# Keeping the DeltaNet outputs in DRAM: one head loop, and the last head interleaved with the first half of the out-projection

**Profiler page.** The page is one execution under the profiler, slowest core; times in us unless marked ns, Lnnn a source line. Parts: engine busy times, 40 slices in busy tenths (PEclk is TensorE's granted clock), DMA queues, the critical chain, the costliest instruction groups (busy, mean ns, idle before and its releaser), DMA issues. The chain is left out here.

```text
span 2976.6 us, 52184 instructions
## 1 busy us (share of the span) xinstructions
PE 2801.0 (94%) x17261; PEld 2707.6 (91%) x17261; DVE 1859.3 (62%) x3028; ACT 1374.1 (46%) x2263; POOL 595.1 (20%) x752
## 2 busy tenths in 40 slices
PE   6889999999896999999999998989999999998797
PEld 6889999999895999999999998989999999997797
DVE  5778888888634466656656665336656665764333
ACT  2133333333335356555655655225555655565422
POOL 4122223222111012211211221001211221122011
PEclk9999999999997999999999999999999999998799
DMA  8766666666531421212211221441221211121042
GB/s 286 244 229 238 237 236 233 238 239 238 180 127 62 140 68 67 70 60 67 70 63 65 69 70 52 162 154 58 71 70 60 73 65 65 62 70 43 24 149 92
DMA packets 99601, 362.14 MB, mean 122 GB/s; under 512 B 12195, under 2 KB 14259, under 8 KB 98659
## 3 DMA queue, kind: packets, MB, share of 16 engines
q1 hardware_dynamic: 69408, 252.74, 24.8%
q0 software_dynamic: 22800, 92.00, 9.1%
q10 hardware_dynamic: 7344, 16.80, 1.6%
HBM read 345.76 MB, written 15.73 MB: 121 GB/s over the span
## 5 line engine op out<-in xcount | busy, mean ns | idle before, releaser
L448 PE MATMUL bank<-h_hi,w_hi 128*128 128x384 f32 x2576 | 962.4, 374 | 31.3 <-DVE h_lo L1148 14.0
L450 PE MATMUL bank<-h_hi,w_lo 128*128 128x384 f32 x2576 | 872.5, 339 | 0.0
L449 PE MATMUL bank<-h_lo,w_hi 128*128 128x384 f32 x2576 | 869.4, 337 | 0.0
L416 DVE TENSOR_TENSOR w_lo<-raw,w_hi 128x1024 fp32r<-128x1024 f32 x418 | 554.0, 1327 | 429.7 <-ACT w_hi L408 393.4
L408 ACT ACTIVATE w_hi<-raw 128x1024 fp32r<-128x1024 f32 x418 | 442.3, 1060 | 471.5 <-PE bank L450 429.5
L448 PEld LDWEIGHTS bank<-h_hi,w_hi 128*128 128x128 f32 x2576 | 491.2, 191 | 49.9 <-issue 32.6
L449 PEld LDWEIGHTS bank<-h_lo,w_hi 128*128 128x128 f32 x2576 | 491.8, 191 | 13.5 <-issue 7.2
L450 PEld LDWEIGHTS bank<-h_hi,w_lo 128*128 128x128 f32 x2576 | 487.8, 189 | 0.0
L1080 DVE SCALAR_TENSOR_TENSOR ada_terms<-raw_ada,cond_rows 128x1024 f32<-128x1024 f32 x256 | 314.5, 1228 | 11.9 <-DMA raw_ada<-in_late 7.4
L448 PE MATMUL bank<-y_hi,w_hi 128*128 128x384 f32 x768 | 263.3, 343 | 31.4 <-DVE y_lo L1208 22.0
L450 PE MATMUL bank<-y_hi,w_lo 128*128 128x384 f32 x768 | 262.1, 341 | 0.0
(11 more groups left out here) (225 smaller groups left out, 4352.0 us busy)
## 6 DMA issues: line engine op xcount, KB each, us to landing
raw<-in_stream SPq DMA_DIRECT2D x482, 512.0 KB, 3.4
raw_ada<-in_late POOLq DMA_DIRECT2D x128, 512.0 KB, 3.6
x_kept<-y POOLq DMA_DIRECT2D x2, 3072.0 KB, 9.8
y<-x_kept POOLq DMA_DIRECT2D x2, 3072.0 KB, 11.0
bias<-in_bias POOLq DMA_DIRECT2D x16, 256.0 KB, 2.9
S<-in_state ACTq DMA_DIRECT2D x16, 256.0 KB, 2.6
out_state_out<-s_out ACTq DMA_DIRECT2D x16, 256.0 KB, 2.3
y<-in_x ACTq DMA_DIRECT2D x1, 3072.0 KB, 20.3
```

Of the source, the lines that this page charges most:

```text
L416: nc.vector.tensor_tensor(w_lo[:, mk % SPLIT_SLOTS, :], raw[:, raw_n % RAW_SLOTS, :], w_hi[:, mk % SPLIT_SLOTS, :].bitcast(F32), ALU.subtr ...
L448: nc.tensor.matmul(bank[:, 0:T], w_hi[:, slot, w], hi[:, kt, :], start=kt == 0, stop=False)
L449: nc.tensor.matmul(bank[:, 0:T], w_hi[:, slot, w], lo[:, kt, :], start=False, stop=False)
L450: last = nc.tensor.matmul(bank[:, 0:T], w_lo[:, slot, w], hi[:, kt, :], start=False, stop=kt == KT - 1)
```

**Old kernel.**

| what | value |
|---|---|
| median of 3 runs | 2972.81 us (2969.71 to 2975.41) |
| the profiled execution | 2978.18 us, span 2976.6 us, mean granted TensorE clock 0.975 |
| TensorE matmul busy | 2801.0 us, 94% of the span |
| VectorE, ScalarE, GpSimd busy | 62%, 46%, 20% |
| HBM | 361.5 MB (345.76 read, 15.73 written), 121 GB/s over the span |
| load of x from x_kept (3 MB), issue to landing, median | 11.0 us |
| store of x to x_kept (3 MB), median | 9.8 us |

**Reference program.**

```python
def deltanet_mix(h, w_in, conv_w, a_log, dt_bias, norm_w, w_out, s0_fwd, s0_bwd):
    proj = h @ w_in
    qkv = silu(short_conv(proj[..., :DN_CONV_WIDTH], conv_w))
    z = proj[..., DN_CONV_WIDTH:DN_CONV_WIDTH + DN_VAL_WIDTH]
    ...
    o_f, s_f = chunk_gated_delta(qh, kh, vh, gh[:, 0], bh[:, 0], s0_fwd)
    o_b, s_b = chunk_gated_delta(rev(qh), rev(kh), rev(vh), rev(gh[:, 1]), rev(bh[:, 1]), s0_bwd)
    o = transpose(o_f + rev(o_b))
    o = rmsnorm(o, norm_w) * silu(z.reshape(B, T, DN_V_HEADS, DN_HEAD_DIM))
    out = o.reshape(B, T, DN_VAL_WIDTH) @ w_out        # 4096 x 2048
    return out, stack([s_f, s_b])
# in the trunk: x = x + gate * out, then the final rmsnorm
```

**Modification.** The gated outputs of each head now go to DRAM (y_kept), so one loop takes 14 heads; a 15th turn (dn1) stands outside it and also loads the first ten rows of y. The middle projection is gone, with one store and one load of x. In the loop the gate of a head (two rows of y) is first copied by GpSimd from rows 0 and 1 to rows 2 and 3, since the next head's gate is written into 0 and 1; the product is stored from there, and GpSimd waits for the store at the end of the turn. The last head's chain (dnE) is merged with the first 96 parts of the out-projection's first half, whose operand is split into h_hi and h_lo (five pieces, "psplit", the last two from rows loaded at the start of dnE). The other 160 parts of that half follow, and beside them the rows of the second half are loaded and split ("yload", "ysplit"). dn1 and dnE have no barrier, nor has outB on TensorE. The order of the weights in the stream is changed to match. The core of the diff:

```diff
+LOOP = 14
 CREDIT = 1000
...
+OUT_PARTS = [("part", k, f) for k in range(2 * KT) for f in range(FILL)]
+OUT_BESIDE = 96
+FIRST_ROWS = [(0, 4, 8), (4, 4, 12), (8, 2, 16), (10, 2, 2), (12, 4, 4)]
+SECOND_AT = {8: ("yload", 0), 10: ("yload", 1), 32: ("ysplit", 0), 40: ("yload", 2), 48: ("ysplit", 1), 56: ("yload", 3),
+             72: ("ysplit", 2), 88: ("ysplit", 3)}
+
+
+def last_plan():
+    plan = [("psplit", n) for n in range(len(FIRST_ROWS))] + merge(_chain, OUT_PARTS[:OUT_BESIDE])
+    for n, part in enumerate(OUT_PARTS[OUT_BESIDE:]):
+        plan += [SECOND_AT[n]] if n in SECOND_AT else []
+        plan += [part]
+    return plan
+
+
 DN_PLANS = {"dnP": DN_PARTS + [("squares",), ("gates",)], "dn0": DN_PLAN + [("gates",)], "dn1": DN_PLAN + [("gates",)],
-            "dnE": DN_CHAIN}
+            "dnE": last_plan()}
 
...
         for phase, turns, split, plain in (("ada", 1, 0, 16 * ADA_GROUPS), ("na", NA_HEADS, 8, 0), ("out0", KT // 2, 4, 0),
-                                           ("ba", 1, 2, 0), ("dnP", 1, 12, 0), ("dn0", GROUP, 12, 0),
-                                           ("outA", KT // 2, 4, 0), ("dn1", GROUP - 1, 12, 0), ("outB", KT // 2, 4, 0)):
+                                           ("ba", 1, 2, 0), ("dnP", 1, 12, 0), ("dn0", LOOP, 12, 0),
+                                           ("dn1", 1, 12, 0), ("dnE", 1, 2 * KT, 0), ("outB", KT // 2, 4, 0)):
             pos[phase] = (n0, m0, split + plain, split, t0, split // 2)
...
+            if phase == "dnE":
+                for n, (at, _, _) in enumerate(FIRST_ROWS):
+                    if k < 2 and k * HALF_K + part == at:
+                        wait_steps(pe, 0, ("dve", f"p_lo{n}"))
+                return
...
+            if phase in ("dn1", "dnE") or (phase, me) == ("outB", "pe"):
+                return
...
         PHASES = [("start", 1), ("ada", 1), ("na", NA_HEADS), ("ysplit0", 1), ("fetch0", 1), ("out0", KT // 2),
-                  ("norm1", 1), ("mod1", 1), ("ba", 1), ("keep0", 1), ("dnP", 1), ("dn0", GROUP),
-                  ("ysplitA", 1), ("fetchA", 1), ("outA", KT // 2), ("keep1", 1), ("dn1", GROUP - 1), ("dnE", 1), ("ysplitB", 1),
-                  ("fetchB", 1), ("outB", KT // 2), ("norm2", 1), ("final", 1)]
+                  ("norm1", 1), ("mod1", 1), ("ba", 1), ("keep0", 1), ("dnP", 1), ("dn0", LOOP),
+                  ("dn1", 1), ("dnE", 1), ("outB", KT // 2), ("norm2", 1), ("final", 1)]
...
+                    if what == "part" and phase != "dnE" and item[2] == FILL // 2 and arg == 10:
                         bank = tile_done(act, phase, turn, 4)
...
-                        act.wait_ge(s["x_out"], 32 if phase == "dn1" else 16)
-                        nc.scalar.activation(y_row(row), bank[:, 0:T], ACT.Silu).then_inc(s["evacuated"], 1)
+                        wait_steps(act, turn, ("pool", "gate_now"))
+                        nc.scalar.activation(y[:, 0, :], bank[:, 0:T], ACT.Silu).then_inc(s["evacuated"], 1)
+                    if what == "psplit":
+                        at, rows, row = FIRST_ROWS[arg]
+                        if arg == 0:
+                            tile_read(act, phase, turn, -1)
+                        act.wait_ge(s["first_in"], 16 if row >= 8 else 32)
+                        done("act", f"p_hi{arg}", nc.scalar.activation(h_hi[:, at:at + rows, :], y[:, row:row + rows, :], ACT.Copy))
+                    elif what == "ysplit":
+
+                        act.wait_ge(stage_in[arg % 2], 16 * (arg // 2 + 1))
+                        kt, rows = 4 * arg, 2 if arg == 3 else 4
+                        if arg == 0:
+                            wait_steps(act, turn, ("pe", "on1"), ("dve", "o_n1"), ("pool", "y1"))
+                        i = nc.scalar.activation(y_hi[:, kt:kt + rows, :], y_stage[:, arg % 2, 0:rows, :], ACT.Copy)
+                        if arg == 3:
+                            i = nc.scalar.activation(y_hi[:, KT - 2:KT, :], y[:, 0:2, :], ACT.Copy)
+                        done("act", f"y_hi{kt}", i)
...
                     elif what == "gates":
                         bank = tile_done(act, phase, turn, 5)
-                        nc.scalar.activation(y_row(row + 1), bank[:, 0:T], ACT.Silu).then_inc(s["evacuated"], 1)
+                        nc.scalar.activation(y[:, 1, :], bank[:, 0:T], ACT.Silu).then_inc(s["evacuated"], 1)
...
             def out(dve, phase, turn, last=False):
...
-                dve.wait_ge(s["x_in"], {"out0": 16, "outA": 32, "outB": 48}[phase])
+                dve.wait_ge(s["x_in"], 16 if phase == "out0" else 32)
                 for k in range(4):
                     if not last or k + LOOKAHEAD < 4:
                         split_lo(dve, phase, turn, k + LOOKAHEAD)
                     if k % 2:
                         tile = k // 2
-                        bank = tile_done(dve, phase, turn, tile)
-                        m = 2 * turn + tile
-                        for g, sl in ((0, slice(0, CTX)), (1, slice(CTX, T))):
-                            xs = x[:, bass.ds(m, 1), sl].rearrange("p a t -> p (a t)")
-                            gate = mods[:, bass.ds(m + (layer * 3 + 2) * KT, 1), g:g + 1].rearrange("p a b -> p (a b)")
-                            i = nc.vector.scalar_tensor_tensor(xs, bank[:, sl], gate, xs, ALU.mult, ALU.add)
-                        i.then_inc(s["evacuated"], 1)
+                        add_to_x(dve, phase, turn, tile, 2 * turn + tile)
+
+            def add_to_x(dve, phase, turn, tile, m):
+                bank = tile_done(dve, phase, turn, tile)
+                at = m + (2 if phase == "out0" else 5) * KT
+                for g, sl in ((0, slice(0, CTX)), (1, slice(CTX, T))):
+                    xs = x[:, bass.ds(m, 1), sl].rearrange("p a t -> p (a t)")
+                    gate = mods[:, bass.ds(at, 1), g:g + 1].rearrange("p a b -> p (a b)")
+                    i = nc.vector.scalar_tensor_tensor(xs, bank[:, sl], gate, xs, ALU.mult, ALU.add)
+                i.then_inc(s["evacuated"], 1)
 
...
+                    elif what == "psplit":
+                        at, rows, row = FIRST_ROWS[arg]
+                        wait_steps(dve, turn, ("act", f"p_hi{arg}"))
+                        done("dve", f"p_lo{arg}", nc.vector.tensor_tensor(h_lo[:, at:at + rows, :], y[:, row:row + rows, :],
+                                                                         h_hi[:, at:at + rows, :].bitcast(F32), ALU.subtract))
+                    elif what == "ysplit":
+                        kt, rows = 4 * arg, 2 if arg == 3 else 4
+                        wait_steps(dve, turn, ("act", f"y_hi{kt}"))
+                        i = nc.vector.tensor_tensor(y_lo[:, kt:kt + rows, :], y_stage[:, arg % 2, 0:rows, :],
+                                                    y_hi[:, kt:kt + rows, :].bitcast(F32), ALU.subtract)
+                        if arg == 3:
+                            i = nc.vector.tensor_tensor(y_lo[:, KT - 2:KT, :], y[:, 0:2, :],
+                                                        y_hi[:, KT - 2:KT, :].bitcast(F32), ALU.subtract)
+                        done("dve", f"y_lo{kt}", i)
...
+                    if phase == "dnE" and what == "part" and item[2] == 2 and arg % 2 == 0 and arg:
+                        dve.wait_ge(s["x_in"], 32)
+                        add_to_x(dve, phase, turn, arg // 2 - 1, arg // 2 - 1)
...
+                if phase == "dnE":
+                    add_to_x(dve, phase, turn, KT - 1, KT - 1)
...
                     done("pool", f"g_mask{c}", i)
 
             def dn(pool, phase, turn):
-                head, _, row, _ = heads(phase, turn)
+                head, _ = heads(phase, turn)
+                gated = y[:, 2:4, :]
+                if phase == "dn1":
+                    lone()
+                    pool.dma_start(y[:, 8:18, :], dram["y_kept"][:, 0:10, :]).then_inc(s["first_in"], 16)
+                if phase in ("dn0", "dn1"):
+                    pool.wait_ge(s["x_out"], 16)
+                    tile_read(pool, phase, turn, -1)
+                    lone()
+                    done("pool", "gate_now", nc.gpsimd.tensor_copy(gated, y[:, 0:2, :]))
+                elif phase == "dnE":
+                    gated = y[:, 0:2, :]
+                    lone()
+                    pool.dma_start(y[:, 2:8, :], dram["y_kept"][:, 10:16, :]).then_inc(s["first_in"], 16)
                 for item in DN_PLANS[phase]:
                     what, arg = item[0], item[1] if len(item) > 1 else None
...
                     elif what == "out_norm":
                         for v in range(2):
-                            wait_steps(pool, turn, ("dve", f"o_n{v}"))
-                            if phase != "dnE":
-                                tile_read(pool, phase, turn, -1)
-                            done("pool", f"y{v}", nc.gpsimd.tensor_tensor(
-                                y_row(row + v), y_row(row + v), o_n[:, v, :], ALU.mult))
```

(109 more changed lines are left out.)

3 lines of the change are left out of this document (1 added, 2 removed).

**Outcome.** The edit saved 2.3% of the run time.

| | before | changed |
|---|---|---|
| median | 2974.11 us (2969.71 to 2979.11, 4 runs) | 2906.89 us (2905.91 to 2908.57, 4 runs) |
| ratio, 95% interval | | 0.9774 (0.9757 to 0.9791) |
| the profiled execution | 2978.18 us, span 2976.6 | 2908.57 us, span 2907.0 |
| mean granted TensorE clock | 0.975 | 0.984 |

67.2 us less, inside the range of 2902 to 2932 us.

What follows compares the result with a forecast made beforehand. TensorE was taken to bound the DeltaNet stage, except in three places where it waits or runs slowly. Removing 262 us and adding 203 gave 59 us less, taken as 57 for collisions: 2916 us, range 2902 to 2932.

Steps and rivals of the forecast that it cites:

- The last head: Last head: the lone chain's 96 us goes; a turn with chain and 96 projection parts, about 102.5 us, is added.
- The edges of the middle: Middle projection, 1844.5 to 2000.7: 156 us removed, with waits of 7.9 and 8.1 us, plus about 3 us at half speed.
- The last projection: Last projection: about 7 us removed, as 768 matmuls at the steady rate take 132 to 134 us against 141.
- The restart after the middle: TensorE after the middle's end at 2000.7: about 3 us of half-speed matmuls, removed with the middle.
- The sign of it: At TensorE's restarts after both middle waits: matmuls of over 0.6 us were cited.
- 17 us for the start of the last turn: Start of the added last turn: 17 us, an estimate, for the split wait, half speed, rows of y and load of x.
- The first split: Start of the last turn: splits stand behind the last gate, about 8 us of wait, then half speed.
- two transfers: Start of the last turn: rows 10 to 15 of y come behind the store; VectorE blocks on x, 11.0 us before.
- collisions of the stream with the loads: Weight stream against the loads: allowance that lowers the forecast gain from 59 to 57 us.
- The way to a slower kernel that was named: Head loop: GpSimd's store wait and gate copy delay masks and inversion 14 times; 5 us a head, about 2986 us; slower 0.025.
- The rival that the dropped barriers carry the gain: Barriers-put-back run: dropped barriers carry the gain outside the last head, 25 to 33 us, 2932 us or more; no chance given.

**Why the prediction was right.**

The main cause: TensorE works through what used to be waits. 67 us went, with the same 17261 TensorE instructions. Two parts carry it, the work beside the last head's chain (32 to 35 us) and the edges of the middle projection (about 24 us), and each was shown by a run.

- **The last head.** The prediction said that 96 of the projection's parts fit beside the last head's chain in about one loop turn. They do: the stretch from the end of the 15th head to the last projection takes 196.7 us, where the chain alone (95.7) and 256 parts (133) take 229. The 95.7 us are the chain with its own waits, 9.2 us for the split of y among them. With the chain alone and all the parts behind it, the changed kernel took 2946.9 us instead of 2906.9 (two chips, on which the kernel before took 2970.4 and 2974.1), and its trace shows 97.8 us of chain at a granted clock of 0.72. So 32 us by the stretches and 35 by the run are this overlap; 5 more us of that run were a load of x issued too late in its program order.
- **The edges of the middle.** The prediction removed 156 us and 3 of half speed and gave back the matmuls. Leaving out the whole middle projection in the kernel before took off 149.7 us, of which 133 are matmuls. With the barrier that stayed in that run (4.75 us idle, 2 lost at half speed) the edges are 23 to 24 us. In the trace of the kernel before they are the wait for the split of y (7.9 us), the wait for GpSimd's masks (8.1 us), a stall of 3.1 us for w_lo, the low part of the weights, while VectorE waited 11.5 us for the load of x, and three stretches of matmuls at half speed, one after each wait, which lost 1.6 to 2.4 us each. The forecast did not name the stall for w_lo; since it took away the whole stretch of time, the stall went with it.
- **The last projection.** 7 us were forecast by steady matmuls (0.172 us each), 7.7 came: 133.1 us against 140.8. Its operand is split and x is loaded beside the matmuls ahead of it. In the kernel before it started at half speed (2.4 us lost), then stood still for 3.3 us for w_lo, while VectorE waited 12.2 us for the load of x, and ran slowly once more (1.7 us). This is read from the two traces and has no run of its own.
- **The clock at restarts.** The restart after the middle was put at about 3 us; its matmuls lost 2.4. At the one that is left 2.0 are lost: after 7.0 us of idle time the matmuls of the changed kernel start 0.32 us apart and then 0.17, the two levels of 1.2 and 2.4 GHz; 13 distances took 4.3 us instead of 2.25. The sign of it is the distance: the forecast had pointed at first matmuls of over 0.6 us, but one at full clock, at 2555.78, shows 0.63 too. The Trainium skill, TensorE: Matmul & The Clock Gate, section "What's actually happening", says that the throttled state is the default and activity releases it; the trace agrees, for the distance falls from 0.32 to 0.17 us while TensorE works without a pause, and after 4.55 us of idle time, with the barriers put back, it is 0.32 us again.

**The step that was mis-sized: 17 us for the start of the last turn. It is 10.9** (196.7 less a turn of 102.5 and 83.3 for 160 parts). The first split cost what was said: 7.0 us idle and 2.0 at half speed. The rest of the 17, some 6 to 8 us, had been put on two transfers, and they cost about 2. The rows 10 to 15 of y landed 5.6 us after their issue at 2565.77, and ScalarE waited 6.4 us for them; but TensorE had ten parts and the first products of the chain to do meanwhile, and it waited only 0.7 us for ScalarE's norm (qk_rs) and 1.7 us for the products of VectorE that use it (dn_qk). VectorE was said to block on the load of x. It never did: the load, issued at 2575.99, landed 11.4 us later, at 2587.4, and VectorE's first instruction on x starts at 2591.23. An estimate had added up latencies on other engines, where only what TensorE then lacks counts.

The forecast was 57 us less and 67.2 came. 6 us of the difference are this step. Another 2 had been taken off for collisions of the stream with the loads, and in the changed kernel TensorE has no wait for weights from the last head on. What is left, 2 us, is less than the four runs of the kernel before differ (2969.7 to 2979.1). The two errors went the same way, towards too small a gain, so the nearness of 2916 to 2906.9 is not owed to errors that cancel.

**The way to a slower kernel that was named did not come.** It was that GpSimd's store, its wait and the copy of the gate delay each head. The turn is 102.52 us against 102.59; the copy ends 6.8 us ahead of the next thing that GpSimd could do. With six more copies in each turn the kernel took 2933.2 us: something of a danger is there, but it is another one. GpSimd was still 1.5 us early; what cost 1.9 us a turn was VectorE, three of whose instructions took 1.91 us longer beside the copies, and TensorE waited 20.5 us for them in 14 turns, against 0.3. The single copy of the change falls at 1131.15 to 1131.97, in a gap of VectorE that lasts until 1133.16.

**The rival that the dropped barriers carry the gain is out.** With all three put back the kernel took 2916.5 us, 9.4 us more in span. Most of it, 4.55 us and a restart, lies at the edge of the 15th turn that the change itself makes.

Added up from the two traces: 32 us for the overlap (229 less 196.7), 25 for the middle (158 less 133), 7.7 for the last projection, 4.4 for the start, 1 for the turns, less 0.8 for the last norm, are 69.3 of the 69.6 us between the spans. The 4.4 us are not the change's: both kernels do the same there, TensorE waited 20.3 us for the weight stream in the one trace and 15.6 in the other, and the profiled execution of the kernel before lies 4 us above its median. The run with the chain alone shows 35 rather than 32 because the splits stand ahead of the lone chain there (97.8 against 95.7 us) and its parts restart once more at half speed behind the wait for x (1.4 us lost). What was not tried is whether more or fewer than 96 parts beside the chain would do better.

**What to carry to other kernels.**

Where the busiest engine is kept waiting by a chain (here it was busy for 71 of 96 us, at a granted clock of 0.76), look for independent work to put beside it, even if that work is at a distance in the program: here an intermediate result sent to DRAM (384 KB a head, 2.9 us, off the path) freed the order, and that paid 32 us at one end and about 24 in the middle. Count each edge between phases as its idle time, its cold restart and its collisions with loads, and then count what remains of the one new edge only by what the busiest engine lacks there, not by the latency of each transfer.

**What the runs showed of the hardware that was not expected.**

In the rows of the run with six more copies, an instruction of GpSimd and one of VectorE, both from SBUF to SBUF, do not slow each other a little: the later one is longer by about what is left of the earlier one. The copy of 0.83 us took 1.60 beside w_lo, w_lo took 1.89 instead of 1.23, and a 128x128 product took 0.91 instead of 0.28. The same stands in the changed kernel: the w_lo at 1139.20 takes 2.30 us instead of 1.23, where GpSimd's product of 1138.73 runs until 1140.42. The Trainium skill, SBUF — State Buffer, section "SBUF: two separate sides", says that the two engines share a port pair that is locked for a whole instruction, also where VectorE has two inputs in SBUF and GpSimd reads it; the trace agrees with its 1.91 us in a turn. Slack on GpSimd's own chain is thus no proof that more of its work is free.
